# Expert stage of a hybrid decoder layer: the order of first gathers, first down weights, the spill table and the overflow rows' turning

**Profile.** The page is one execution under the profiler, slowest core; times in us unless marked ns, Lnnn a source line. Parts: engine busy times, 40 slices in busy tenths (PEclk is TensorE's granted clock), DMA queues, the critical chain, the costliest instruction groups (busy, mean ns, idle before and its releaser), DMA issues.

```text
span 1855.3 us, 42972 instructions
## 1 busy us (share of the span) xinstructions
PE 1707.5 (92%) x18830; PEld 1214.1 (65%) x18830; DVE 803.5 (43%) x1588; ACT 326.9 (18%) x591; POOL 173.7 (9%) x223
## 2 busy tenths in 40 slices
PE   7999999999998689999999998499999999999970
PEld 5454444998898244568778885387777777777740
DVE  3946766567664821110233333443333233333216
ACT  3124334121222220111222222000000000000002
POOL 3000000132221400000000000040000000000003
PEclk9999999899998899999999998699999999999995
DMA  5433110231132231523000002589999999999937
GB/s 202 153 120 130 34 37 15 67 76 40 48 76 93 91 136 34 193 90 107 12 12 13 23 12 103 210 278 389 387 396 402 395 404 396 395 402 394 392 133 271
DMA packets 92137, 332.17 MB, mean 179 GB/s; under 512 B 15766, under 2 KB 38412, under 8 KB 83180
## 3 DMA queue, kind: packets, MB, share of 16 engines
q1 hardware_dynamic: 78732, 279.03, 40.6%
q0 software_dynamic: 9600, 38.57, 6.2%
q10 hardware_dynamic: 3696, 12.98, 1.8%
HBM read 284.65 MB, written 40.66 MB: 175 GB/s over the span
## 4 chain that ended last, share of the span: by engine, by line
PE 87%; DVE 7%; issue 2%; DMA 1%; ACT 1%; DVEq 1%; SPq 0%; ACTq 0%; POOLq 0%
PE bank L1146 19%; PE bank L720 13%; PE bank L1167 13%; PE bank L1040 6%; PE bank L1120 6%; PE bank L1000 6%; PE bank L938 2%; PE bank L1112 2%; PE bank L949 2%; DVE arena L1513 2%; PE bank L1084 2%; PE bank L1026 1%; PE bank L946 1%; PE bank L1018 1%; DVE arena L2057 1%
## 5 line engine op out<-in xcount | busy, mean ns | idle before, releaser
L1146 PEld LDWEIGHTS bank<-arena 128*64 128x64 f32 x8448 | 353.4, 138 | 49.2 <-issue 32.2
L1146 PE MATMUL bank<-arena 128*64 128x96 f32 x8448 | 359.6, 248 | 23.9 <-DVE arena L2000 23.9
L720 PE MATMUL bank<-arena 128*128 128x512 f32 x576 | 249.8, 594 | 2.6 <-DVE arena L1508 1.8
L1167 PE MATMUL bank<-arena 128*96 128x512 f32 x528 | 234.5, 597 | 1.5 <-DVE arena L2023 1.5
L720 PEld LDWEIGHTS bank<-arena 128*128 128x128 f32 x576 | 108.9, 190 | 140.0 <-issue 140.0
L2000 DVE STREAM_TRANSPOSE arena<-arena 32x256 f32<-32x256 f32 x396 | 172.0, 434 | 19.7 <-DMA arena<-d_xn,itab 13.7
L1167 PEld LDWEIGHTS bank<-arena 128*96 128x96 f32 x528 | 83.5, 163 | 128.3 <-issue 122.8
L1040 PE MATMUL bank<-arena 128*128 128x128 f32 x1024 | 119.5, 276 | 1.1 <-DVE arena L1834 1.1
L1040 PEld LDWEIGHTS bank<-arena 128*128 128x128 f32 x1024 | 117.1, 192 | 2.2 <-issue 1.9
L2028 DVE COPY arena<-bank 96x512 f32<-96x512 f32 x33 | 22.7, 687 | 211.1 <-PE bank L1167 210.8
L1120 PE MATMUL bank<-arena 128*128 128x512 f32 x256 | 111.3, 593 | 1.2 <-ACT arena L1408 1.2
(11 more groups left out here) (329 smaller groups left out, 1998.4 us busy)
## 6 DMA issues: line engine op xcount, KB each, us to landing
arena<-in_w_exp_gate SPq DMA_DIRECT2D x33, 2048.0 KB, 22.3
arena<-in_w_exp_up SPq DMA_DIRECT2D x33, 2048.0 KB, 23.0
arena<-in_w_exp_down SPq DMA_DIRECT2D x33, 2048.0 KB, 22.6
d_y<-arena ACTq DMA_DIRECT2D x33, 384.0 KB, 8.9
arena<-in_w_in_tiles SPq DMA_DIRECT2D x18, 512.0 KB, 3.7
d_y<-arena POOLq DMA_DIRECT2D x1, 8064.0 KB, 37.2
arena<-in_x SPq DMA_DIRECT2D x4, 1024.0 KB, 8.5
arena<-in_w_mix_out SPq DMA_DIRECT2D x2, 2048.0 KB, 8.2
```

The source lines that it names most:

```text
L720: m = pe.matmul(banks[2 * s + h][:, :], wring[s][:, k, :], hT[:, k, 512 * h:512 * h + 512], start=(k == 0), stop=(k == KT - 1))
L1146: m = pe.matmul(bank[h:h + 64, f * CAP:(f + 1) * CAP], w[:, k, f * P + h:f * P + h + 64], xbT[s][:, k, :], start=(k == 0), stop=(k == KT - 1))
L1167: m = pe.matmul(banks[5 + h][0:CAP, :], hidT[:, k, :], WD[s][:, k, 512 * h:512 * h + 512], start=(k == 0), stop=(k == 3))
```

**Old kernel.**

| what | value |
|---|---|
| time, median of 3 runs (lowest, highest) | 1857.6 us (1855.16, 1859.64) |
| profiled execution: its own time | 1856.94 us |
| profiled execution: span | 1855.3 us |
| TensorE matmul busy | 1707.5 us, 92% |
| share of TensorE in the chain that ended last | 87% |
| first gather (block 0), issued at 1189.62: until landing | 10.15 us |
| gate and up products, L1146 (8448 matmuls): busy, idle ahead of them | 359.6 us, 23.9 us |
| down products, L1167 (528 matmuls): busy, idle ahead of them | 234.5 us, 1.5 us |
| VectorE transposes, L2000: busy, idle ahead of them | 172.0 us, 19.7 us |

**Task.**

```python
def hierarchical_moe(h, w_rg, b_rg, w_re, b_re, w_gate, w_up, w_down):
    ...
    top_v, top_i = lax.top_k(logits2, EXPERT_TOP_K)
    gates = g1 * jax.nn.softmax(top_v, axis=-1)
    eid = grp[:, None] * EXPERTS_PER_GROUP + top_i
    ...
    def run_block(args):
        tok, gate, e = args
        xb = hf[tok]
        hid = jax.nn.silu(xb @ w_gate[e]) * (xb @ w_up[e])
        return (hid @ w_down[e]) * gate[:, None].astype(xb.dtype)
```

**Change tried.**

1. SyncE loads the down weights of blocks 0 and 1 only after both first gathers have landed (before: block 1's right behind its up weights, block 0's after the index table).
2. VectorE turns the rows of block 0 before the slot part of the spill table, and those of block 1 before the part that counts overflow blocks; the small tables move to other buffers, and two semaphore increments move ahead of them. ScalarE waits for `slots_ready` only before the overflow blocks.
3. The rows of the first overflow block are turned between the last block's hidden product and its down result, and SyncE asks for that block's weights one block earlier (`lead` 1 instead of 2).

```diff
-        RK = unit(46)[:, 0:256].rearrange("p (i e) -> p i e", i=TT)
+        RK = unit(17)[:, 0:256].rearrange("p (i e) -> p i e", i=TT)
...
             load_gate(1, 1)
             load_up(1, 1)
+            sp.wait_ge(*reached("table_read"))
+            sp.wait_ge(sem("xb_loaded0"), 16)
+            sp.wait_ge(sem("xb_loaded1"), 16)
+            load_down(0, 0)
             load_down(1, 1)
-            sp.wait_ge(*reached("table_read"))
-            load_down(0, 0)
             load_gate(0, 2, 2)
...
-            with sp.Fori(0, OVER) as o:
-                with sp.If(o < n_over):
-                    e = sp.value_load(eid_i[0:1, ds(o, 1)], min_val=0, max_val=NE - 1)
-                    load_gate(0, e, o + NE, 2)
-                    load_up(0, e, o + NE, 2)
-                    load_down(0, e, o + NE, 2)
-                sp.nop()
+            for first, end, lead in ((0, 1, 1), (1, OVER, 2)):
+                with sp.Fori(first, end) as o:
+                    with sp.If(o < n_over):
+                        e = sp.value_load(eid_i[0:1, ds(o, 1)], min_val=0, max_val=NE - 1)
+                        load_gate(0, e, o + NE, lead)
+                        load_up(0, e, o + NE, lead)
+                        load_down(0, e, o + NE, lead)
+                    sp.nop()
...
-            act.wait_ge(*reached("slots_ready"))
...
             blocks(act, experts_act)
+            act.wait_ge(*reached("slots_ready"))
...
             tsc(c32[4], c32[4], float(NE * CAP - CAP), None, ALU.add)
 
+            dve.sem_inc(sem("hid_ready"), 1)
+            dve.sem_inc(sem("y_evac1"), 1)
+            tokens_dve(0, 0, 0, 1)
             tsc(RT, RK, float(CAP), None, ALU.is_ge)
...
-            tokens_dve(0, 0, 0, 1)
+            tokens_dve(1, 1, 0, 1)
             tt(cmpo, c32[2].rearrange("p (o e) -> p o e", o=1).to_broadcast((P, OVER, NE)),
...
-            dve.sem_inc(sem("hid_ready"), 1)
-            dve.sem_inc(sem("y_evac1"), 1)
...
                     tokens_dve(s, n + 2, ns + 1, 1)
+                if left == 0:
+                    with dve.Fori(0, 1) as o:
+                        with dve.If(o < n_over):
+                            tokens_dve(0, o + NE, o + NE // 2, 1)
+                        dve.nop()
                 down_dve(s, n, ns)
 
-            tokens_dve(1, 1, 0, 1)
...
-            with dve.Fori(0, OVER) as o:
-                with dve.If(o < n_over):
-                    tokens_dve(0, o + NE, o + NE // 2, 2)
-                    hidden_dve(o + NE)
-                    down_dve(0, o + NE, o + NE // 2)
-                dve.nop()
+            for first, end in ((0, 1), (1, OVER)):
+                with dve.Fori(first, end) as o:
+                    with dve.If(o < n_over):
+                        if first > 0:
+                            tokens_dve(0, o + NE, o + NE // 2, 2)
+                        hidden_dve(o + NE)
+                        down_dve(0, o + NE, o + NE // 2)
+                    dve.nop()
```

More of the change, by code:

```diff
@@ L280, in program @@
         MS, MA = hB[:, :, 64:96], hB[:, :, 96:128]
-        RK = unit(46)[:, 0:256].rearrange("p (i e) -> p i e", i=TT)
[L282 to L285, removed]
+        RK = unit(17)[:, 0:256].rearrange("p (i e) -> p i e", i=TT)
+        RT = unit(17)[:, 256:512].rearrange("p (i e) -> p i e", i=TT)
+        c32 = [unit(17)[:, 512 + 32 * i:544 + 32 * i] for i in range(5)]
+        cmpb = unit(21)[:, 128:128 + NE * MORE].rearrange("p (e m) -> p e m", m=MORE)
+        cmpo = unit(20)[:, 128:128 + NE * OVER].rearrange("p (b e) -> p b e", e=NE)
         s8 = [routing[:, 8 * i:8 * i + 8] for i in range(14)]
@@ L1982, in _ @@
             tsc(c32[4], c32[4], float(NE * CAP - CAP), None, ALU.add)
[L1984 to L1991, removed]
             def tokens_dve(s, n, ns, lead):
@@ L2003, in tokens_dve @@
                 dve.sem_inc(sem("xb_turned"), 1)
+            dve.sem_inc(sem("hid_ready"), 1)
+            dve.sem_inc(sem("y_evac1"), 1)
             tokens_dve(0, 0, 0, 1)
+            tsc(RT, RK, float(CAP), None, ALU.is_ge)
+            tt(RK, RK, b3(io_base, NE), ALU.add)
+            tt(RT, RT, b3(c32[4], NE), ALU.mult)
+            tt(RK, RK, RT, ALU.add)
+            for a in range(2):
+                tt(RT, RK, O2[a], ALU.mult)
+                red(s8[9 + a], RT, ALU.add)
+                dve.tensor_copy(slots_i[:, 8 * a:8 * a + 8], s8[9 + a])
+            tokens_dve(1, 1, 0, 1)
             tt(cmpo, c32[2].rearrange("p (o e) -> p o e", o=1).to_broadcast((P, OVER, NE)),
@@ L2044, in _ @@
             tt(gates[:, 8:16], gates[:, 0:8], s8[6], ALU.mult)
+            n_over = dve.value_load(nover_i[0:1, :], min_val=0, max_val=OVER)
             blocks(dve, experts_dve)
-            n_over = dve.value_load(nover_i[0:1, :], min_val=0, max_val=OVER)
-            with dve.Fori(0, OVER) as o:
-                with dve.If(o < n_over):
-                    tokens_dve(0, o + NE, o + NE // 2, 2)
-                    hidden_dve(o + NE)
-                    down_dve(0, o + NE, o + NE // 2)
-                dve.nop()
+            for first, end in ((0, 1), (1, OVER)):
[6 more added lines that the diff above has]
+                    dve.nop()
             def add_rows(i):
```

**Effect.** New time over old: 0.9953, so close to no change.

The changed kernel took 1848.14 us (median of 7 runs, 1843.17 to 1851.97) and the kernel before 1856.91 us in 7 runs beside it: a ratio of 0.9953, with a 95% interval from 0.9938 to 0.9967, or 8.8 us less. Its profiled execution took 1843.17 us, the fastest of its seven, with a span of 1841.5 us.

What follows compares the result with a forecast made beforehand. TensorE was taken to set the time through the whole expert stage. From 1857.6 us, 2 us at the front and 7.6 us at the end were subtracted, giving 1848 us, range 1843.5 to 1852.

Steps and rivals of the forecast that it cites:

- 2 us at the front: Front of the expert stage: of 5.7 us from the earlier first gate product most is given back, 2 us kept.
- 7.6 us at the end: Overflow block: the 7.02 us wait shrinks to about 1 us, gate and up products need 10.8 instead of 12.40 us.
- 1 us for entering VectorE's loop: Ahead of the overflow block: about 1 us of loop entry remains of TensorE's 7.02 us wait.
- The other part of the term: Overflow block: gate and up products need about 10.8 instead of 12.40 us, as the clock has no idle stretch.
- Its first half: Front: first gather lands near 1194.2 instead of 1199.88, so the first gate product starts 5.7 us earlier.
- The 4.4 us that the forecast took for a row gather: First gather: time a row gather took on quiet queues, used to place its landing near 1194.2.
- The second half: Front: spill table ready near 1212 instead of 1208.25, third block's rows turned near 1236.3, most of 5.7 us given back.
- the 18.7 us from the table to the third gather's landing: Third block's gather: 18.7 us assumed to repeat behind the spill table, though part is contention that may fall.
- The strongest way to a slower kernel: Third gather still later, TensorE stalls 10 us, early overflow loads delay last blocks' weights: about 1863 us; slower given 0.03.

**Why the prediction came out as it did.**

The forecast was 1848 us, made of 2 us at the front and 7.6 us at the end; the measured median is 1848.14. That the sum fits so closely is partly luck: by the two traces the front came out 2.8 us worse than forecast, and the end with 1.15 us and the tail behind it with 1.1 us made up for most of that.

**Main cause: the overflow rows turned beside the last down product.** In the kernel before TensorE stood still for 7.02 us between the last expert's down product and the overflow's gate product, until VectorE had turned the overflow's rows, which it did behind its copy of the last down result. These are VectorE's rows of the kernel before:

```profile
1776.35 0.69 DVE L2028 COPY arena<-bank 96x512 f32<-96x512 f32 x1 [7.20 <-PE bank L1167]
1777.70 5.37 DVE L2000 STREAM_TRANSPOSE arena<-arena 32x256 f32<-32x256 f32 x12 [0.66 <-issue]
```

With the turning moved ahead of that copy, that wait is gone. From the last expert's down product to the overflow's 27.28 us fell to 18.53. With only the end of the kernel changed (and the small tables in their new buffers) the distance was again 18.53 us, and the kernel took 1848.67 us against 1860.39 before (ratio 0.9949, 0.9922 to 0.9976). With only the weights of that block asked for earlier nothing moved (27.39 us, ratio 0.9999); with only the turning moved it was 19.19 us and the ratio 0.9958 (0.9942 to 0.9975).

**The end, forecast 7.6 us, measured 8.75.** The mechanism was right, the size was not. Of the 7.02 us wait I kept 1 us for entering VectorE's loop, but the turning ends well before the down product does: in the changed kernel it ran from 1765.14 to 1770.50 us, and the down product to 1772.32.

```profile
1764.67 0.55 DVE L2027 TENSOR_TENSOR arena<-arena,bank 128x384 f32<-128x384 f32 x1 [4.81 <-PE bank L1149]
1765.14 5.36 DVE L1994 STREAM_TRANSPOSE arena<-arena 32x256 f32<-32x256 f32 x12
1772.42 0.69 DVE L2032 COPY arena<-bank 96x512 f32<-96x512 f32 x1 [1.92 <-PE bank L1170]
```

VectorE even waits 1.92 us there for TensorE, so no part of the loop entry is left on the path. The other part of the term, gate and up products in 10.8 instead of 12.40 us because TensorE has no idle stretch ahead of them, came out at 10.78, with a granted clock of 1.00 where it was 0.86 before.

**The front, forecast to gain 2 us, lost 0.8 in the changed kernel's trace: this is the step that failed.** Its first half was right. The first gather landed 4.10 us after its issue instead of 10.15, and the first gate product started 10.76 us after the index table instead of 16.81, 6.05 us earlier where 5.7 was forecast. (The 4.4 us that the forecast took for a row gather belong to a gather of results at the end of the kernel; it was close all the same.) In the four traces with the later down loads this landing took 4.1 to 4.3 us, in the four with the early loads 9.5 to 10.7. The DMA share shows the crowding. The first row is the kernel before, from the gather's issue to its landing (stretch, length, busy time and count of TensorE, its weight loads, VectorE, ScalarE and GpSimd, then the granted clock, the DMA share and GB/s):

```profile
1189.62:1199.88 10.26, 0.00 (x0) 0.00 (x0) 4.55 (x16) 0.00 (x0) 1.93 (x2) 0.50 1.00 320
```

and the same stretch of the changed kernel:

```profile
1184.88:1189.00 4.12, 0.00 (x0) 0.00 (x0) 1.04 (x5) 1.28 (x1) 1.93 (x2) 0.50 0.46 119
```

With down loads of 2 MB in flight the queues were full (share 1.00) while 0.4 MB of rows was to come in; without them they were not half busy. The Trainium skill (DMA: Bandwidth & Descriptors, "Queues, rings and completion order") says that each DMA engine takes packets in turn from all queues that hold work, so that a gather queued on one ring still shares the engines with loads on another. The trace agrees: the gather came in a queue of its own, and took 6 us longer beside the loads.

The second half was forecast as a give-back: the new order makes the spill table later, and with it the third block's rows. That came: `slots_ready` 3.5 us later (22.97 instead of 19.47 us after the index table, ends of the last copy), the third gather landed 40.86 us after the index table instead of 38.50, and TensorE waited 4.29 us. By the forecast's own sum the third gate product would have started 0.4 us later than before (1236.3 against 1235.9 us), so nothing of the gain was left; the 2 us were kept all the same, because part of the 18.7 us from the table to the third gather's landing was contention that might fall. That is the term that was mis-sized: this stretch fell by 1.1 us (17.89 instead of 19.03 us, from the end of the last copy), and the third gate product started 0.9 us earlier than before (46.49 us after the index table instead of about 47.40, the middle of the row of 256). What the forecast left out is the price of the wait in TensorE's clock. The stretches of the changed kernel in the wait and behind it, in the same columns:

```profile
1226.00:1230.20 4.20, 0.00 (x0) 0.00 (x0) 3.88 (x9) 0.00 (x0) 0.00 (x0) 1.00 1.03 345
1230.20:1237.30 7.10, 7.06 (x128) 6.99 (x128) 6.37 (x14) 0.00 (x0) 4.91 (x6) 0.76 1.01 366
```

TensorE stood still in the first stretch, and the granted clock in the second was 0.76 in the mean: the 128 matmuls of the third gate product took 7.15 us, where the 128 ahead of the wait took 5.50. The Trainium skill (TensorE: Matmul & The Clock Gate, "What's actually happening") knows two levels only, 1.2 and 2.4 GHz, so 0.76 is a stretch that held both. The trace agrees with two levels as far as the other stretches shown go, 0.50 in the two idle ones above and 1.00 in the wait. The bill of the front, from the starts: 6.05 us gained by the earlier first gate product, 0.72 lost as the first three products ran slower (18.91 instead of 18.19 us to the first down product), 4.29 lost in the wait, and 1.85 lost in the products up to block 1's down product beyond the wait, 1.7 of them in the third gate product. That is -0.8 us. In a second trace, with only the front changed, the third gather landed 15.22 us after its issue instead of 12.45, the wait was 7.92 us and the front lost 3.6 us, and the kernel took 1860.44 us against 1860.39 (ratio 1.0003, 0.9988 to 1.0018). These losses are differences of single traces: from the index table to block 1's down product the four traces with the old front took 52.58 to 54.80 us, the two with the changed front 53.58 and 56.34. So whether the front lost a little or nothing is open; a gain of 2 us, which would be 50.8 us, shows in neither.

That the order made the wait is shown by moving the third gather ahead of the spill table: the wait was gone, block 1's down product came 47.64 us after the index table instead of 53.58, and the kernel took 1839.53 us (ratio 0.9891, 0.9874 to 0.9908; of this gain 6.7 us are in none of the distances and stay unexplained). In the changed kernel's trace that gather was not slower in landing than before the change (12.45 us after its issue instead of 13.6); it was issued later, 28.39 us after the index table instead of 24.89. And with VectorE's old order but the later down loads the front gained 3.6 us. The two parts of the front pull against each other: the loads gain, the new order gives it back.

**The tail, not forecast.** From the overflow's down product to the end of the span the four kernels with the new end and its early loads took 57.7 to 58.5 us, the one with the turning alone 58.0, the three with the old end 58.8. With the old end VectorE idled 13.54 us before the first sum, with nothing shown that it waited for, while it runs through the empty rounds of the overflow loop; with the new end it idles 11.73 to 12.26 us (11.86 in the changed kernel), and the gather of results ends it. So the empty rounds are no longer what the first sum waits for; why was not tested.

**The strongest way to a slower kernel**, as forecast, had a wait of 10 us for the third gather and late weights in the last blocks. The wait came, with 4.29 and 7.92 us; the weights of those blocks were not late: all eight traces have 527.95 or 527.96 us from block 1's down product to the last expert's.

**What to carry to other kernels.**

When work is moved ahead on an engine, look at what now stands behind it on that engine, and whom that feeds: here turning rows ahead of a small table started TensorE 1.6 us earlier, but made the table 7.9 us later, and in the traces that cost more than it gained, because a third engine waited for the table before it issued the next gather. Put a transfer that the next product needs ahead of bookkeeping that is needed at the end of the kernel only. A short wait costs more than its length when TensorE's clock is lower behind it (here 1.7 us more on a wait of 4.29), so forecast it with the slower products behind it.

**What the runs showed of the hardware.**

A gather of 96 rows of 4 KB landed 4.1 us after its issue with a DMA share of 0.46, 10.15 us beside down loads with a share of 1.00, and 12.45 and 15.22 us in the two traces of the changed front, where four slot writes stood ahead of it and weights were loading. Between executions the 30 blocks between block 1 and the last expert differed by 0.01 us, while the work ahead of the expert stage differed by up to 7.8 us: distances inside a stage tell a cause that single times of a whole execution do not. Twenty skipped rounds of a loop on VectorE took 13.54 us in the three traces with the old end; in the changed kernel, where the loop is split in two, they took at most 11.86.
